# Router on raw rows in column groups, and three routes for the layer norm behind it

**Trace summary.** How to read it: one execution, slowest core, us unless ns; L and a number is a source line. 1 busy time by engine, 2 the same in 40 slices (tenths; PEclk the granted TensorE clock), 3 DMA queues, 4 the chain that set the end, 5 groups by cost and what they waited for, 6 DMA issues and landing times.

```text
span 767.7 us, 10774 instructions
## 1 busy us (share of the span) xinstructions
PE 738.3 (96%) x3578; PEld 610.7 (80%) x3578; DVE 602.8 (79%) x810; ACT 437.3 (57%) x597; POOL 71.0 (9%) x94
## 2 busy tenths in 40 slices
PE   3999999999999999999999989999999999999993
PEld 2888877888888888888888868888888888888882
DVE  5699977776668866534457888999999999999987
ACT  5522135648322244623231376888888888888884
POOL 5000000000000000000011111111111111110314
PEclk9999999999999999999999999999999999999998
DMA  9844657232344352323279678999999999999593
GB/s 294 244 99 98 202 142 206 81 111 83 110 133 115 109 165 83 110 88 105 84 255 352 219 273 308 380 379 383 388 386 382 393 393 375 398 388 382 180 209 115
DMA packets 137923, 176.58 MB, mean 230 GB/s; under 512 B 15467, under 2 KB 75607, under 8 KB 137863
## 3 DMA queue, kind: packets, MB, share of 16 engines
q1 hardware_dynamic: 129328, 156.00, 59.8%
q0 software_dynamic: 7616, 19.34, 8.2%
q10 hardware_dynamic: 934, 0.69, 0.3%
HBM read 165.11 MB, written 19.11 MB: 240 GB/s over the span
## 4 chain that ended last, share of the span: by engine, by line
PE 83%; DVE 8%; DMA 3%; ACT 2%; SPq 2%; issue 1%; POOL 0%; ACTq 0%; DVEq 0%
PE bank L1937 25%; PE bank L1939 25%; PE bank L1938 25%; PE bank L2229 3%; DMA raw<-in_w_in_dram 2%; DVE w_lo L1125 2%; SPq L621 1%; DVE conv L1195 1%; DVE conv_odd L1195 1%; PE bank L1932 1%; DMA x_in<-in_x_sample_dram 1%; PE bank L2155 1%; PE bank L2194 1%; PE bank L1973 1%; ACT probs L793 1%
## 5 line engine op out<-in xcount | busy, mean ns | idle before, releaser
L1125 DVE TENSOR_TENSOR w_lo<-raw,w_hi 128x1024 fp32r<-128x1024 f32 x103 | 125.1, 1221 | 78.8 <-ACT w_hi L741 78.6
L741 ACT CAST w_hi<-raw 128x1024 fp32r<-128x1024 f32 x103 | 107.0, 1048 | 102.7 <-PE bank L1939 98.8
L1937 PE MATMUL bank<-xT_hi,w_hi 128*128 128x512 f32 x352 | 139.0, 395 | 2.9 <-DVE xT_lo L1163 1.8
L1939 PE MATMUL bank<-xT_hi,w_lo 128*128 128x512 f32 x352 | 137.8, 391 | 0.0
L1938 PE MATMUL bank<-xT_lo,w_hi 128*128 128x512 f32 x352 | 137.6, 391 | 0.0
L1937 PEld LDWEIGHTS bank<-xT_hi,w_hi 128*128 128x128 f32 x352 | 66.5, 189 | 17.9 <-issue 3.5
L1937 PE MATMUL bank<-w_hi,xgT_hi 128*128 128x512 f32 x196 | 79.2, 404 | 0.0
L1939 PEld LDWEIGHTS bank<-xT_hi,w_lo 128*128 128x128 f32 x352 | 66.4, 189 | 14.0
L1938 PEld LDWEIGHTS bank<-xT_lo,w_hi 128*128 128x128 f32 x352 | 66.4, 189 | 13.3
L1939 PE MATMUL bank<-w_hi,xgT_lo 128*128 128x512 f32 x196 | 76.7, 391 | 0.0
L1938 PE MATMUL bank<-w_lo,xgT_hi 128*128 128x512 f32 x196 | 76.5, 390 | 0.0
(11 more groups left out here) (311 smaller groups left out, 1510.0 us busy)
## 6 DMA issues: line engine op xcount, KB each, us to landing
raw_more<-in_w_e_dram SPq DMA_DIRECT2D x48, 512.0 KB, 6.1
raw<-in_w_e_dram SPq DMA_DIRECT2D x48, 512.0 KB, 6.8
raw_late<-in_w_e_dram SPq DMA_DIRECT2D x48, 512.0 KB, 6.0
raw_rows<-in_w_e_dram SPq DMA_DIRECT2D x48, 512.0 KB, 6.9
raw<-in_w_in_dram SPq DMA_DIRECT2D x28, 512.0 KB, 6.5
raw<-in_w_gate_dram SPq DMA_DIRECT2D x24, 512.0 KB, 3.8
y_scratch<-zeros SPq DMA_DIRECT2D x8, 512.0 KB, 5.3
raw<-in_w_o_dram SPq DMA_DIRECT2D x8, 512.0 KB, 3.9
```

The costliest lines, as they stand in the source:

```text
L741: act.copy(hi_slot(j), raw_slot(j)).then_inc(hi_cast, 1)
L1125: dve.tensor_tensor(lo_slot(j), raw_slot(j), hi_slot(j).bitcast(F32), ALU.subtract).then_inc(lo_cast, 1)
L1937: pe.matmul(out, hi_l, hi_r, start=start, stop=False)
L1939: return pe.matmul(out, lo_l, hi_r, start=False, stop=stop)
```

**Timings so far.**

- time, median of 3 (lowest to highest): 768.32 us (768.15 to 769.16)
- the profiled execution's own time: 769.48 us
- its span: 767.7 us
- busy: PE, DVE, ACT, POOL: 738.3, 602.8, 437.3, 71.0 us
- share of the chain that ended last: PE, DVE, DMA, ACT: 83%, 8%, 3%, 2%
- granted TensorE clock (mean): 0.993

**Computes.**

```python
x = layer_norm(ALPHA * x + m, ln1_g, ln1_b)      # m: the mixer's output, merged @ w_o + b_o
# grouped_moe(x, ...):
s = sigmoid(xt @ w_router)                       # 512 x 16
sb = (s + b_router).reshape(-1, N_GROUPS, 4)     # best group, then top 2 experts in it
w = w / sum(w)                                   # the chosen s as gates
for e in range(N_EXPERTS):
    h = silu(xt @ w_e1[e]) * (xt @ w_e3[e])
    y = y + gates[:, e:e+1] * (h @ w_e2[e])
x = layer_norm(ALPHA * x + f, ln2_g, ln2_b)      # f: y
```

**Modification.** The router's weights are multiplied by `ln1_g` and centred once (their column sums come from one small matmul with ones), so that rows go to the router as they are, neither centred nor scaled: `turn_x1` transposes `x1`, and 1/std is multiplied onto the 16 logits of a token. `route` takes two tiles at once (256 tokens), and writes the chunks of channels into four column groups of 32; a second matmul with `fold` turns the logits back and adds the four parts. The rows then are centred and multiplied by `ln1_g` in one instruction (`weigh_x1`). Tiles 0 and 1 are scaled on ScalarE, and `ln1_b` is added to them by an accumulating transfer; in tile 2 TensorE adds std times `ln1_b`, and ScalarE scales on the way out of PSUM; in tile 3 VectorE does both. The stores of tiles 3 and 2 now lie between weight loads, and the two blank tiles of `xg` are written by ScalarE instead of a DMA. Buffers move, so that `ln1_b` lies in a later slot of `raw_rows`.

```diff
+        def store_x1(t):
+            if t == 2:
+                for half in range(2):
+                    sp.wait_ge(*drained(("biased", half)))
+            else:
+                sp.wait_ge(x1_ready[t], 1 if t == 3 else 16)
+            sp.dma_start(x1_dram[tokens_of(t), :], x1[:, t, :]).then_inc(x1_stored, 16)
...
-                sp.wait_ge(unit_used, U_MOE)
-                for q in range(2):
-                    sp.dma_start(xg[:, q, :], y_dram[tokens_of(q), :]).then_inc(xg_blank, 16)
-                sp.wait_ge(*filled(("x1T", TT - 1, 1)))
-                for t in range(TT):
-                    sp.wait_ge(x1_ready[t], 1)
-                    sp.dma_start(x1_dram[tokens_of(t), :], x1[:, t, :]).then_inc(x1_stored, 16)
-            elif j == U_MOE + 3 * MORE + 4:
+                store_x1(0)
+                store_x1(1)
+                sp.wait_ge(weighted, TT)
+            elif j == U_MOE + 3 * MORE + 1:
+                store_x1(3)
+            elif j == U_MOE + 3 * MORE + 3:
+                store_x1(2)
                 sp.wait_ge(gathered[0], 16)
...
             act.wait_ge(rstd_ready, 6 + t)
-            for half in range(2):
-                cols = slice(half * 512, (half + 1) * 512)
-                act.activation(x1n[t][:, cols], x1[:, t, cols], ACT.Identity, scale=rstd[:, t:t + 1],
-                               bias=mu_rstd[:, t:t + 1]).then_inc(normalised, 1)
+            act.wait_ge(weighted, t + 1)
+            act.activation(x1[:, t, :], x1[:, t, :], ACT.Copy, scale=rstd[:, t:t + 1]).then_inc(normalised, 1)
...
-        def score(t):
-
-            if t == 0:
-                act.wait_ge(*drained("router_bias"))
-            act.wait_ge(*filled(("router", t)))
-            act.activation(scoresT[0:EXPERTS, tokens_of(t)], bank(("router", t))[0:EXPERTS, tokens_of(t)],
-                           ACT.Sigmoid, bias=router_col[0:EXPERTS, 0:1]).then_inc(frees(("router", t)), 1)
-
+        def copy_parts(pair):
+
+            cols = slice(256 * pair, 256 * pair + 256)
+            act.wait_ge(*filled(("router", pair)))
+            act.copy(logit_parts[:, cols], bank(("router", pair))[:, cols]).then_inc(frees(("router", pair)), 1)
+
+        copy_x1T(0)
+        copy_x1T(1)
         normalise(0)
         normalise(1)
-        copy_x1T(0)
-        normalise(2)
-        copy_x1T(1)
-        normalise(3)
         copy_x1T(2)
-        score(0)
         copy_x1T(3)
-        score(1)
-        cast_hi(U_MOE)
-        score(2)
-        score(3)
-        cast_hi(U_MOE + 1)
+        copy_parts(0)
+        copy_parts(1)
+        act.wait_ge(logits_ready, 1)
+        act.activation(r_s[:].rearrange("p t g e -> p (t g e)"), r_sb[:].rearrange("p t g e -> p (t g e)"),
+                       ACT.Sigmoid).then_inc(scored, 1)
+        for half in range(2):
+            cast_hi(U_MOE + half)
+            act.wait_ge(*filled(("biased", half)))
+            act.activation(x1[:, 2, half * 512:(half + 1) * 512], bank(("biased", half))[:], ACT.Copy,
+                           scale=rstd[:, 2:3]).then_inc(frees(("biased", half)), 1)
+        for q in range(2):
+            act.activation(xg[:, q, :], iota[:, 0:1].to_broadcast([P, D]), ACT.Copy, scale=0.0).then_inc(xg_blank, 1)
         cast_hi(U_MOE + 2)
         cast_hi(U_MOE + 3)
...
-        def scale_x1(t):
-
-            dve.wait_ge(normalised, 2 * t + 2)
-            dve.tensor_tensor(x1[:, t, :], x1n[t], ln1_g[:], ALU.mult).then_inc(scaled, 1)
-            dve.wait_ge(scaled, t + 1)
-            dve.tensor_tensor(x1[:, t, :], x1[:, t, :], ln1_b[:], ALU.add).then_inc(x1_ready[t], 1)
+        def weigh_x1(t):
+
+            dve.wait_ge(*filled(("x1T", t, 1)))
+            dve.scalar_tensor_tensor(out=x1[:, t, :], in0=x1[:, t, :], scalar=mv[:, t, 0:1], in1=ln1_g[:],
+                                     op0=ALU.subtract, op1=ALU.mult).then_inc(weighted, 1)
+
+        def per_chunk(at):
+            return vec[:, at:at + DC].unsqueeze(2).to_broadcast([P, DC, EXPERTS])
...
-        dve.tensor_tensor(w_routed[:], w_router[:], vec[:, V_LN1G:V_LN1G + DC].unsqueeze(2).to_broadcast([P, DC, EXPERTS]),
-                          ALU.mult).then_inc(router_scaled, 1)
+        dve.memset(w_centred[:, :, EXPERTS:32], 0.0).then_inc(router_centred, 1)
+        dve.tensor_tensor(w_centred[:, :, 0:EXPERTS], w_router[:], per_chunk(V_LN1G), ALU.mult).then_inc(
+            dve_step, 1)
+        dve.tensor_tensor(w_biased[:], w_router[:], per_chunk(V_LN1B), ALU.mult).then_inc(dve_step, 1)
+        dve.wait_ge(dve_step, step(2))
+        dve.tensor_reduce(w_sums[:, 0, :], w_centred[:, :, 0:EXPERTS].rearrange("p c e -> p e c"), AX.X,
+                          ALU.add).then_inc(columns_summed, 1)
+        dve.tensor_reduce(w_sums[:, 1, :], w_biased[:].rearrange("p c e -> p e c"), AX.X, ALU.add).then_inc(
+            columns_summed, 1)
+        dve.tensor_reduce(fold[:], ident.rearrange("p (j m) -> p m j", m=32)[:, 0:EXPERTS, :], AX.X,
+                          ALU.add).then_inc(router_scaled, 1)
...
                 dve.wait_ge(*filled("router_bias"))
-                dve.tensor_copy(router_col[0:EXPERTS, :], bank("router_bias")[0:EXPERTS, 0:1]).then_inc(
+                dve.scalar_tensor_tensor(out=w_centred[:, :, 0:EXPERTS],
+                                         in0=bank("router_bias")[:, 0:EXPERTS].unsqueeze(1).to_broadcast(
+                                             [P, DC, EXPERTS]), scalar=-1.0 / D, in1=w_centred[:, :, 0:EXPERTS],
+                                         op0=ALU.mult, op1=ALU.add).then_inc(router_centred, 1)
+                dve.tensor_copy(router_row[:], bank("router_bias")[:, EXPERTS:2 * EXPERTS]).then_inc(
                     frees("router_bias"), 1)
-                scale_x1(0)
+                weigh_x1(0)
+                weigh_x1(1)
+        weigh_x1(2)
+        weigh_x1(3)
+        dve.wait_ge(weighted, TT)
         dve.wait_ge(rstd_ready, 6 + TT - 1)
-        for t in range(1, TT):
-            scale_x1(t)
+        dve.scalar_tensor_tensor(out=x1[:, 3, :], in0=x1[:, 3, :], scalar=rstd[:, 3:4], in1=ln1_b[:], op0=ALU.mult,
+                                 op1=ALU.add).then_inc(x1_ready[3], 1)
...
         dve.wait_ge(router_scaled, 9)
-        cast_lo(U_MOE)
+        dve.wait_ge(rstd_ready, 6 + TT - 1)
+        dve.wait_ge(*drained("router_bias"))
         dve.wait_ge(*filled("r_s"))
-        scores = bank("r_s")[:, 0:TT * EXPERTS].rearrange("p (t g e) -> p t g e", t=TT, g=4)
-        dve.tensor_tensor(r_sb[:], scores, per_tile(b_router[:]), ALU.add).then_inc(dve_step, 1)
-        dve.tensor_copy(r_s[:], scores).then_inc(frees("r_s"), 1)
+        dve.tensor_tensor(r_sb[:], bank("r_s")[:, 0:TT * EXPERTS].rearrange("p (t g e) -> p t g e", t=TT, g=4),
+                          rstd[:].unsqueeze(2).unsqueeze(3).to_broadcast([P, TT, 4, 4]), ALU.mult).then_inc(
+            frees("r_s"), 1)
+        dve.wait_ge(*drained("r_s"))
+        dve.tensor_tensor(r_sb[:], r_sb[:], per_tile(router_row[:]), ALU.add).then_inc(logits_ready, 1)
+        dve.wait_ge(scored, 1)
+        dve.tensor_tensor(r_sb[:], r_s[:], per_tile(b_router[:]), ALU.add).then_inc(dve_step, 1)
...
+        cast_lo(U_MOE)
         cast_lo(U_MOE + 1)
         cast_lo(U_MOE + 2)
+        split_xg(0, 0)
         cast_lo(U_MOE + 3)
...
+            if n == 1:
+                pool.tensor_tensor(std[:, t:t + 1], var_eps[:, t:t + 1], rstd[:, t:t + 1], ALU.mult).then_inc(
+                    rstd_ready, 1)
+                return
...
-        for t in range(TT):
-            root(1, t)
+        def bias_x1(t):
+            pool.wait_ge(normalised, t + 1)
+            pool.dma_start(x1[:, t, :], A["ln1_b"][0].partition_broadcast(P), accum_op=ALU.add).then_inc(
+                x1_ready[t], 16)
+
+        root(1, 0)
+        root(1, 1)
+        bias_x1(0)
+        root(1, 2)
+        pool.wait_ge(rstd_ready, 6 + 2)
+        pool.tensor_scalar(std_diagonal[:], ident, std[:, 2:3], None, ALU.mult).then_inc(diagonal_ready, 1)
+        root(1, 3)
+        bias_x1(1)
...
-        pool.wait_ge(xg_blank, 16 * 2)
+        pool.wait_ge(xg_blank, 2)
...
         def router_bias():
 
-            pe.wait_ge(late_loaded, 16 * 4)
             open_bank("router_bias")
+            pe.wait_ge(columns_summed, 2)
+            pe.matmul(bank("router_bias")[:, 0:2 * EXPERTS], ones, w_sums[:].rearrange("p k e -> p (k e)"),
+                      start=True, stop=True).then_inc(fills("router_bias"), 1)
+
+        def turn_x1(t):
+
+            for half in range(2):
+                pe.wait_ge(*drained(("mixed", half, t)))
+                turn(("x1T", t, half), lambda k: x1[:, t, (4 * half + k) * P:(4 * half + k + 1) * P])
+
+        def route(pair):
+
+            open_bank(("router", pair))
+            if pair == 0:
+                pe.wait_ge(router_centred, 2)
+            cols = slice(256 * pair, 256 * pair + 256)
+            for t in (2 * pair, 2 * pair + 1):
+                for half in range(2):
```

(124 more changed lines are left out.)

**Outcome.** New time over old: 1.0096, so slower.

The changed kernel takes 775.4 us (median of 4, 774.49 to 778.06) against 768.24 us for the kernel before, measured beside it: 7.2 us slower, ratio 1.0096 with a 95% interval of 1.0082 to 1.011. The profiled execution is the slowest of the four (778.06 us), so its trace shows up to 2.7 us more loss than the median.

A forecast was written before the change was run, and what follows sets the result against it. TensorE was taken to bound the kernel, with a chain through router, lists and first gather ending this stage. The gather, held by the last store, starts 1.5 us earlier: 768.3 - 1.5 = 766.8 us, between 764.9 and 769.3.

The forecast's parts named there:

- the router loses most of its cost: Router before the choice of experts: two overlapping passes replace four of 1.92 us, so selection starts 3.1 us earlier, near 448.5.
- The strongest way to slower: Router matmuls: column groups run serially, 3.4 us per pair; gather at 460.3, time 769.5 us; chance of slower overall 0.13.
- the stores become the later condition of the gather: At the first gather: the last store of x1 lands near 457.6, after the lists, ready near 456.
- tile 1's accumulating transfer starts near 444.5 and lands near 449.5: Ahead of the x1 stores: this transfer starts only after tile 3's moments, and stores and loads follow its landing.
- tile 2's store lands 8 us after tile 1's store goes out: Queue of stores and loads: 2.6 MB at 400 GB/s take 6.6 us, about 8 with latency, ending near 457.6.
- the gather starts when the last store lands: First gather: starts near 457.6 with the last store's landing, 1.5 us before the old 459.13.
- the gather's delay is the only price: From the gather to the end: its start, 1.5 us earlier, passes straight into the total, with no other cost counted.
- the likeliest case: Whole kernel: about half of the router's gain is kept, giving 766.8 us; chance of over 0.2% faster 0.50.

**Why the prediction was wrong.**

The measured cause is the last store of `x1`. The first gather may start only when all four stores have landed. The change put three weight loads of 512 KB in front of the last one (the first of their units is cast at 495.8 us, 30 us after the gather starts), and made it wait for tile 1's accumulating transfer, the DMA from GpSimd that adds `ln1_b` to tile 1's rows, which itself started late. The last store landed at 464.5 us; in the kernel before, the stores were done at 454.25, ahead of the lists. With the stores ahead of the loads, and tile 1's accumulating transfer issued earlier on GpSimd, the same change took 766.37 us against 768.47 before; as it stands it took 775.4. Those two moves take back the whole loss.

The forecast was 766.8 us, faster, in a range up to 769.3. Its steps one by one:

- That the router loses most of its cost, as column groups overlap: right. 7.7 us of router matmuls became 2.1 for the same number of columns, VectorE's bias addition was forecast near 448.5 and came at 448.05, and the first list came 3.6 us earlier (3.1 forecast). The strongest way to slower that was named, column groups one after another at 3.4 us per pair of tiles (two of the old passes took 3.8), did not happen. The Trainium skill says in "TensorE: Matmul & The Clock Gate", Part 3 (Packing small matmuls), that matmuls at different tile positions of the array run concurrently. The 2.1 us agree.
- That the stores become the later condition of the gather: right in kind.
- That tile 1's accumulating transfer starts near 444.5 and lands near 449.5: 445.88 and 451.1. Its 5 us were nearly right (5.2 here, up to 6.4 in the runs). It started late: the two GpSimd instructions ahead of it took 1.53 and 0.74 us beside VectorE instructions with two inputs from SBUF, instead of 0.55 and 0.19 us without them. "SBUF: two separate sides" in "SBUF — State Buffer" of the Trainium skill says that a VectorE instruction with two SBUF inputs and a GpSimd instruction that reads SBUF share a port, and one waits for the other. The two durations agree with that.
- That tile 2's store lands 8 us after tile 1's store goes out: this is the step that failed. It took 13.4 us (451.1 to 464.5). The forecast divided 2.6 MB by 400 GB/s, the best slices of the old trace. It left out tile 1's own store, which goes first: six transfers, 3.15 MB, moved, and at 400 GB/s that alone is 1.3 us more. And the stretch carried 237 GB/s in the mean, with slices of 82 to 257 near its start and a trickle in its last 2 us. In another profile with the same order of the queue, the one with more matmuls that only keep TensorE working, it took 10.7 us at 295 GB/s and had no trickle; why the queue runs below 400 in these slices is left open. With four stores ahead of the loads the time fell by 4.7 us to 770.72, and with tile 3's store alone moved ahead of the loads it did not fall (775.06): the three loads in front of the last store are what held it. With the earlier transfer alone the kernel still took 773.45 us, as the loads were still in front.
- That the gather starts when the last store lands: put at nothing, and it was 0.96 us (464.50 to 465.46; the same 0.96 with the stores first, 458.55 to 459.51). Of the 7.9 us by which the gather came later than forecast (465.46 against 457.6), 5.4 are the store's step, 1.6 the late transfer and 0.96 this one.
- That the gather's delay is the only price: wrong by omission. Waiting 9.4 us for it, TensorE fell to a granted clock of 0.50 for its first expert matmuls, and needed 305.7 us from there to the end instead of 303.6. With more matmuls that only keep TensorE working in front, the clock stayed at 1.00 and that stretch took 304.4 us, but the median fell by only 0.9 us.

So the likeliest case was built from a best-case transfer rate, with one store left out, at the place where two conditions of the gather nearly met. From 459.4 on, when TensorE's last matmuls that keep it working had ended, every microsecond of waiting counted in full, and the range had no room for it.

**What to carry to other kernels.**

When a chain is shortened, list everything that its end waits for, and cost the new last arrival by what the queue does in that stretch with all that stands in front of it, not by its best rate. Transfers that a consumer waits for go ahead of prefetches on the same queue: here the same change lost 7 us with three loads of 512 KB in front of the last store, and gained 2 with the stores first and their input made earlier. And a wait of TensorE can cost more than its own length: here the clock was at 0.50 behind it, and the traces put that at 1 to 2 us more.
